# Position bias of a hybrid attention layer: eight spreads inside SBUF, one a head, in place of a scratch tensor and two gathers

**Profile.** The page is one execution under the profiler, slowest core; times in us unless marked ns, Lnnn a source line. Parts: engine busy times, 40 slices in busy tenths (PEclk is TensorE's granted clock), DMA queues, the critical chain, the costliest instruction groups (busy, mean ns, idle before and its releaser), DMA issues.

```text
span 229.9 us, 2586 instructions; the slowest of 8 cores (227.9 to 230.0 us)
## 1 busy us (share of the span) xinstructions
PE 215.9 (94%) x1073; PEld 113.3 (49%) x1073; DVE 67.8 (29%) x131; ACT 55.5 (24%) x111; POOL 5.4 (2%) x12
## 2 busy tenths in 40 slices
PE   7999999999899999999999979999899999997871
PEld 7799988998333744556533323323233333332230
DVE  0378589925311575336220020201100010010001
ACT  3467399603201251215210110200101001001001
POOL 1000100010200000000000000000000000000000
PEclk9999999999998888888888888888888888888887
DMA  6999999999999999999999999999999999999941
GB/s 152 297 306 342 324 341 351 303 348 325 351 331 339 336 342 339 325 345 339 345 329 334 342 344 341 348 341 348 335 345 344 348 345 318 329 342 335 307 156 46
DMA packets 9908, 73.31 MB, mean 319 GB/s; under 512 B 1264, under 2 KB 2201, under 8 KB 3370
## 3 DMA queue, kind: packets, MB, share of 16 engines
q1 hardware_dynamic: 9648, 72.98, 95.1%
q10 hardware_dynamic: 250, 0.18, 0.2%
HBM read 72.88 MB, written 0.27 MB: 318 GB/s over the span
## 4 chain that ended last, share of the span: by engine, by line
PE 76%; DMA 20%; DVE 1%; issue 1%; ACT 1%; POOL 0%; POOLq 0%; DVEq 0%
PE ps L421 39%; DMA ring<-w_down 14%; DMA ring<-w_q 6%; PE ps L441 5%; PE ps L443 5%; PE ps L442 5%; PE ps L478 3%; PE ps L485 2%; PE ps L435 2%; PE ps L747 2%; PE ps L733 1%; PE ps L692 1%; PE ps L623 1%; PE ps L614 1%; PE ps L456 1%
## 5 line engine op out<-in xcount | busy, mean ns | idle before, releaser
L421 PE MATMUL ps<-ring,h2T 128*64 128x512 f32 x128 | 34.8, 703 | 0.3 <-issue 0.3
L421 PE MATMUL ps<-ring,own 128*64 128x512 f32 x128 | 33.2, 664 | 0.8 <-DMA ring<-w_q 0.8
L421 PE MATMUL ps<-ring,uT 128*64 128x512 f32 x96 | 26.3, 702 | 2.0 <-DMA ring<-w_down 1.3
L421 PEld LDWEIGHTS ps<-ring,h2T 128*64 128x64 f32 x128 | 10.1, 156 | 21.3 <-issue 21.3
L421 PEld LDWEIGHTS ps<-ring,own 128*64 128x64 f32 x128 | 9.1, 147 | 18.2 <-issue 17.3
L1274 DVE TENSOR_SCALAR u<-ps,rs 128x512 f32<-128x512 f32 x4 | 3.0, 751 | 48.7 <-PE ps L421 48.7
L421 PEld LDWEIGHTS ps<-ring,uT 128*64 128x64 f32 x96 | 7.6, 156 | 18.8 <-issue 14.7
L996 ACT ACTIVATE uT<-ps 128x512 f32<-128x512 f32 x4 | 2.4, 597 | 58.6 <-PE ps L806 58.6
L1022 DVE TENSOR_TENSOR w_lo<-ring,w_hi 128x1024 fp32r<-128x1024 f32 (+1 forms) x12 | 13.4, 1154 | 6.4 <-ACT w_hi L854 6.4
L854 ACT ACTIVATE w_hi<-ring 128x1024 fp32r<-128x1024 f32 (+1 forms) x12 | 11.5, 998 | 10.3 <-PE ps L443 5.3
L421 PE MATMUL ps<-ring,oT 128*64 128x512 f32 x48 | 13.3, 705 | 0.5 <-issue 0.5
(11 more groups left out here) (223 smaller groups left out, 270.0 us busy)
## 6 DMA issues: line engine op xcount, KB each, us to landing
ring<-w_up SPq DMA_DIRECT2D x16, 1024.0 KB, 22.1
ring<-w_down SPq DMA_DIRECT2D x15, 1024.0 KB, 23.2
ring<-w_gate SPq DMA_DIRECT2D x6, 2048.0 KB, 25.2
ring<-w_o SPq DMA_DIRECT2D x3, 2048.0 KB, 33.3
ring<-w_q SPq DMA_DIRECT2D x2, 2048.0 KB, 17.6
ring<-w_out SPq DMA_DIRECT2D x2, 2048.0 KB, 29.7
ring<-w_mv SPq DMA_DIRECT2D x2, 1024.0 KB, 16.7
xT<-xT SPq DMA_DIRECT2D x2, 1024.0 KB, 21.3
```

What stands on the lines that cost most here:

```text
L421: ins = pe.matmul(acc[TOK * half:TOK * half + TOK, :], act_of(k), w[:, k, HALF * half:HALF * half + HALF], start=first and k == 0, stop=la ...
```

**Old kernel.**

| | profiled execution, slowest core |
|---|---|
| busy, share of the span | PE 94%, DVE 29%, ACT 24%, POOL 2% |
| mean transfer rate | 319 GB/s over the span, 73.31 MB |
| packets | 9908, of them 1264 under 512 B and 2201 under 2 KB |
| spans of the eight cores | 227.9 to 230.0 us |
| granted TensorE clock, mean of each core | 0.87 on two cores, 0.99 or more on six |
| the chain that ended last | PE 76%, DMA 20%, of this `w_down` 14% |
| transfers into `bias` | 2 of 192 KB, 20.4 us from issue to landing |
| VectorE's addition to `bias` (L1108) | starts at 54.2 us, 0.69 us |
| the scores with bias (L1161) | start at 77.7 us |

**Task.**

```python
qi = jnp.arange(BLOCK)[:, None]
kj = jnp.arange(2 * BLOCK)[None, :]
dist = qi + BLOCK - kj
bias = rel_bias.astype(jnp.float32)[t5_bucket(dist)]     # depends on the distance and the head alone
bias = jnp.transpose(bias, (2, 0, 1)).reshape(G, R, BLOCK, 2 * BLOCK)
band = (dist >= 0) & (dist < WINDOW)
s = jnp.where(valid[None, :, None, None], s + bias, -jnp.inf)   # G = 2 groups of R = 4 heads
```

**Change tried.** The scratch tensor and the write to it go. SyncE waits for ScalarE's copy into `rows_sb` and issues eight transfers, one a head, from SBUF to SBUF: the source is the one partition that holds the head's row, read 64 times from places that step by one element, the destination 64 partitions of `bias`.

```diff
-        skew = nc.dram_tensor("skew", [HS, DIST], F32)
...
             sp.wait_ge(mss_ready, 1)
             load(4)
-            sp.wait_ge(rows_out, 16)
-
-            for g in range(GS):
-                sp.dma_start(bias[TOK * g:TOK * g + TOK, :, :],
-                             bass.AP(skew, RS * g * DIST, [[1, TOK], [DIST, RS], [1, KW]])).then_inc(bias_in, 16)
+            sp.wait_ge(rows_copied, 1)
+            for h in range(HS):
+                g, r = divmod(h, RS)
+                row = rows_sb[h:h + 1, :]
+                sp.dma_start(bias[TOK * g:TOK * g + TOK, r, :],
+                             bass.AP(row.tensor, row.offset, [row.ap[0], [1, TOK], [1, KW]])).then_inc(bias_in, 16)
             load(6)
             sp.wait_ge(xss_ready, 1)
             load(5)
...
             act.activation(rows_sb[0:HS, :], bank(6, 0, DIST)[0:HS, :], ACT.Copy).then_inc(rows_copied, 1)
-            act.wait_ge(rows_copied, 1)
-            act.dma_start(skew.ap(), rows_sb[0:HS, :]).then_inc(rows_out, 16)
...
-            dve.wait_ge(bias_in, 32)
+            dve.wait_ge(bias_in, 16 * HS)
```

More of the change, by code:

```diff
@@ L267, in hybrid_layer @@
         ones_set = sem("ones_set")
-        rows_ready, rows_copied, rows_out, bias_in, bias_done = (
-            sem("rows_ready"), sem("rows_copied"), sem("rows_out"), sem("bias_in"), sem("bias_done"))
+        rows_ready, rows_copied, bias_in, bias_done = (
+            sem("rows_ready"), sem("rows_copied"), sem("bias_in"), sem("bias_done"))
         mrs_spread, xrs_spread = sem("mrs_spread"), sem("xrs_spread")
```

**Predicted.** The prediction took the weight stream, with DMA engines busy throughout, as the bound: 13.0 us more for the bias, about 2 us taken back by overlap, 231.15 + 11 = 242.2 us, range 230.8 to 246.0.

**Effect.** The kernel now needs 1.4% more time.

| | before | after |
|---|---|---|
| time, median of 6 runs each | 231.09 us | 234.66 us |
| ratio, with its 95% interval | | 1.0143 (1.0113 to 1.0172) |
| profiled execution, its own time | 231.95 us | 234.86 us |
| its slowest core, span | core 4, 230.0 us | core 6, 233.1 us |

The kernel is slower by 1.4%, about 3.3 us by the ratio (the two medians differ by 3.6 us); the prediction was 242.2 us. The two profiled executions also differ in the granted clock of TensorE (0.91 on four cores after, 0.87 on two before), but that is not the cause of the loss: over the six runs after, the cores with a granted clock of 0.97 or more had spans of 230.8 us in the mean, against 228.6 us on the six such cores of the profiled execution before, and 228.9 us in 26 later runs of the kernel before, whose cores all had 0.97 or more.

The account below looks back on a forecast made before the run.

Parts of the forecast that it names:

- dropping the write and its round trip: Write to skew and SyncE's wait: issued long before, no round-trip wait on the path, so little goes.
- six more issues: SyncE's queue: issuing grows from 1.50 us to about 6 us, w_gate still about 15 us before bias lands; price 0.
- the source would hold up the stream near 48 us: Bias transfers in the weight stream: all 16 engines reading one SBUF partition per head delay the weights behind them.
- TensorE would wait for `w_q` near 61 us: TensorE at w_q: the delayed stream makes it wait near 61 us, hiding VectorE's wait for bias.
- a single partition is what they crowd at: Source of each bias transfer: one partition may deliver only one sixteenth of 442 GB/s, 27.6 GB/s.
- 14.2 us at 27.6 GB/s: Bias transfers: 0.39 MB at a single partition's estimated rate, in place of 1.2 us at 340 GB/s.
- in which the engines do little else: 13.0 us more: DMA engines during the bias transfers: little else moves, so the stream loses 13.0 us more.
- about 2 us: Bias transfers: overlap between heads, and with weights behind them, should take back about 2 us.
- the end moves by the same: Kernel end: it moves as much as TensorE's wait for w_q, 231.15 + 11 = 242.2 us.
- is not made up later: Weight stream after 48 us: a delay there persists, since everything behind it has to be moved as well.
- The strongest way to the other side: Bias source: a repeatedly read partition serves all engines at usual rate, transfers stay 1.2 us, fewer HBM reads help: 230.8 us.
- one port's load, 14.5 us: Bias source, by the skill's figure: eight partitions share one port of about 27 GB/s, so the transfers take 14.5 us.

**Why the prediction was right in its direction and wrong in its size.**

The main cause: eight rows on neighbouring partitions (0 to 7) are read 64 times each by all 16 DMA engines at once. The engines queue up at what these partitions share and leave it up to 11 us apart (by the 16 parts of the next panel on the slowest core). Each later transfer lands in 16 parts and TensorE needs them all, so the slowest engine sets the time: at the last weights the parts are still 7.5 us apart, in place of 3.2 us, and the kernel ends 3.3 us later (ratio 1.0143, interval 1.0113 to 1.0172). With the rows on partitions 0, 4, 8, ... 28, and all else as in the change, the ratio is 1.0011 (0.9986 to 1.0036); with as many bytes of other data (the bias's values left out), taken from 64 partitions of SBUF, it is 0.9980; with eight transfers out of memory 1.0007; with half of the heads read from their rows in SBUF 1.0087 (1.0047 to 1.0127).

- That nothing would be gained by dropping the write and its round trip: right. Reading from SBUF with no crowding gave 0.9980 (0.9958 to 1.0002), no clear gain.
- That six more issues cost nothing: right. Issuing took 7.9 us after the change. With eight transfers from memory it took 6.1 us, the `w_gate` transfer behind them went out 6.6 us after the `w_q` transfer ahead of them in place of 2.1 us, and the ratio was 1.0007.
- That the source would hold up the stream near 48 us, and TensorE would wait for `w_q` near 61 us: right. The wait grew from at most 1.5 us to between 1.7 and 7.0 us. That a single partition is what they crowd at: wrong. Each transfer of the run with the rows four apart reads one partition too, and its loss is gone.
- That the bias would take 14.2 us at 27.6 GB/s: too long. The packets ran from 43.5 to 53.2 us on average, 9.7 us, which is 41 GB/s for 0.39 MB. I had put all eight rows behind one bottleneck of a sixteenth of the best rate; the run with the rows four apart shows that rows some partitions away do not crowd each other.
- The step that failed is the one after it: "in which the engines do little else: 13.0 us more", of which an overlap of "about 2 us" was taken back, and "the end moves by the same". The bias packets took 3.9 us of 16 engines in place of 1.8 us, so the stream lost 2.2 us of engine time, not 11: 3.9 us of 16 engines in 9.7 us are 6 engines on average with a bias packet, and the others carried weights (194 to 254 GB/s on the slowest core from 47 to 53 us, 415 GB/s from 56 to 59 us). That what delays the stream "is not made up later" failed too: the mean of the 16 parts was 1.3 us later for `w_q`, and for the last weights it is 221.1 us before and after. By what this was made up, the traces do not settle.
- What reached the end in its place was missing from the sum: the distance between the engines. It grew from 3.2 to 7.5 us at the last weights, which made their last part 1.9 us later in the mean of the cores and 3.6 us later on the latest core (223.0 to 226.6 us). The metric is the slowest core, so it takes the worst of eight. On that core the last part of `w_q` was 6.2 us later than before and that of the last weights 4.4 us later, so over two thirds of that delay were never made up. That the predicted direction came out is therefore in part luck: the sum had no term for the distance, and the terms that it had left nothing at the end.
- Also missing: with the longer wait TensorE ran at a granted clock of 0.50 for 3.4 to 10.2 us on seven cores. It made TensorE later still, but on the slowest core TensorE had caught up with the weights again before the end.
- The strongest way to the other side, a partition that serves all engines at the usual rate, came true only for rows four apart (1.0011), and no gain from reads that leave HBM showed there.

The Trainium skill (SBUF — State Buffer, Door 1: The DMA port swizzle) puts partitions 0 to 3 on one port of about 27 GB/s and 4 to 7 on another, and rows four apart, from 0 to 28, on eight. The runs agree in part: 41 GB/s lies between one such port and two, and the loss goes with the rows four apart. The prediction counted the eight rows as one port's load, 14.5 us; by that table they are two ports' load, an estimate of 7.2 us, and 9.7 us were measured. One run does not fit the rate: four heads from partitions 0 to 3, one port by the table, would take 7.2 us as well (an estimate), but all bias packets of that run passed in 6.3 us on average (5.8 to 7.4 us over the cores). No run here reads rows that share a port by the table without being neighbours, so the grouping itself was not tested.

**What to carry to other kernels.**

Before many engines are made to read one small source, ask where it lies: spread the rows over partitions, as here four apart, which costs one wider matmul and nothing measurable. That four apart is enough is shown for these eight rows; other distances were not run. Where transfers of many MB follow in the same queue, price a crowded transfer by what it does to the slowest engine, not by its bytes over a rate: look at the first and the last part of the transfers behind it. A mean DMA share near 1.0 hides that the engines are 8 us apart.

**What the runs showed of the hardware.**

- A distance between DMA engines, once made, stays, as far as the landings show it: the 16 parts of a transfer lie 8.4 us apart at 60 us and 7.5 us at 220 us, over 160 us and more than 50 MB with a mean DMA share of 0.99 to 1.00.
- A 768 B packet takes 36 ns in the median before the change, from memory. In the changed kernel 194 of 512 took over 100 ns, against 28 before; from 64 partitions of SBUF it was 2. With the rows four apart the median was 58 ns and 16 took over 100 ns.
- Four heads on partitions 0 to 3 alone are enough for a loss (1.0087, 1.0047 to 1.0127), eight on 0 to 7 gave 1.0143 (1.0113 to 1.0172).
- The cores of one program fare differently with the same transfers: the wait for `w_q` was 1.7 us on one and 7.0 us on another.
- TensorE's granted clock fell from 1.00 to 0.50 (2.4 to 1.2 GHz) at 63 to 66 us on seven of the eight cores during or just after their waits of 1.7 to 7.0 us for `w_q`; on the eighth, with a wait of 2.7 us, it did not, nor on any core before, with waits of at most 1.5 us, nor with half of the heads read from SBUF, with waits of at most 2.1 us. Core 6, with the longest wait, stayed low the longest, 10.2 us.
